# Score products of two heads issued back to back on both halves of the partitions, in two of three attentions of a two-layer trunk

## The diff under test

In attentions 0 and 1 the scores of heads i and i+1 are issued together in even steps, after both banks are free, and VectorE takes both row extremes one behind the other; odd steps issue no scores. Attention 2 keeps one head a step. In attention 0 the order of heads becomes 0, 4, 1, 5, 2, 6, 3, 7, so that each pair has one head on the lower and one on the upper 64 partitions; `column` puts row sums and outputs where they were. Nothing else moves: the same products, of the same sizes, in the same banks.

```diff
+        def column(a, s):
+            return s // 8 * 8 + s % 8 // 2 + 4 * (s % 2) if a == 0 else s
+
         def head0(s):
-            t, h = divmod(s, 8)
+            t, h = divmod(column(0, s), 8)
...
+        def with_scores(a, i):
+            if a == 2:
+                return [i] if i < NS else []
+            return [i, i + 1] if i < NS and i % 2 == 0 else []
...  (ScalarE, attend)
-                                   accum_out=stats[:, 64 + s:65 + s]).then_inc(psA_free, 1)
+                                   accum_out=stats[:, 64 + column(a, s):65 + column(a, s)]).then_inc(psA_free, 1)
...  (TensorE, attend)
-                    if i < NS:
-                        pe.wait_ge(psA_free, f["A"] + (i - 1 if i >= 2 else 0))
-                        q, k, _ = cfg["head"](i)
-                        pe.matmul(score_bank(i)[:, 0:P * len(keys_of(i // 8))], q, k,
+                    for j in with_scores(a, i):
+                        pe.wait_ge(psA_free, f["A"] + (j - 1 if j >= 2 else 0))
+                    for j in with_scores(a, i):
+                        q, k, _ = cfg["head"](j)
+                        pe.matmul(score_bank(j)[:, 0:P * len(keys_of(j // 8))], q, k,
                                   start=True, stop=True).then_inc(psA_full, 1)
...
-                        c = s % cfg["per"] * cfg["n"]
+                        c = column(a, s) % cfg["per"] * cfg["n"]
...  (VectorE, attend)
-                    if i < NS:
-                        n = P * len(keys_of(i // 8))
-                        g = f["A"] + i
-                        dve.wait_ge(psA_full, g + 1)
-                        dve.tensor_reduce(stats[:, 32 + i:33 + i], score_bank(i)[:, 0:n], AX.X,
+                    for j in with_scores(a, i):
+                        n = P * len(keys_of(j // 8))
+                        dve.wait_ge(psA_full, f["A"] + j + 1)
+                        dve.tensor_reduce(stats[:, 32 + j:33 + j], score_bank(j)[:, 0:n], AX.X,
                                           ALU.min).then_inc(bias_ready, 1)
```

## The computation

```python
def attend(q, k, v):                       # per head: softmax(q k^T * scale) v
    s = jnp.einsum("bqhgd,bkhd->bhgqk", qblk, k).astype(jnp.float32) * scale
    p = jax.nn.softmax(s, axis=-1).astype(v.dtype)
    return jnp.einsum("bhgqk,bkhd->bqhgd", p, v)

# layer 0: 8 query heads of 64, 2 key/value heads (4 query heads share one)
a = attend(q, k_all, v_all).reshape(B, S, GQA_HEADS * HEAD_DIM)
# layer 1: 4 differential heads, each two attentions of width 64
o1 = attend(dq[:, :, :, 0:1], k_d[:, :, :, 0], v_d)
o2 = attend(dq[:, :, :, 1:2], k_d[:, :, :, 1], v_d)
od = rms_norm((o1 - lam * o2)[:, :, :, 0], sub_g) * (1.0 - LAMBDA_INIT)
om = attend(q[:, :, :, None], k_m, v_m)[:, :, :, 0]      # 8 heads of 96
# every sub-layer reads modulation vectors m = silu(cond) @ ada_w + ada_b
```

## The kernel as it stood

| what | value |
|---|---|
| median of three runs | 1473.11 us |
| profiled execution, its time / its span | 1476.61 / 1474.7 us |
| mean granted TensorE clock | 0.909 of full |
| TensorE busy | 1316.5 us (89%) |
| VectorE, ScalarE, GpSimd busy | 919.4, 755.2, 225.5 us |
| score products (line 1440), first and last start | 126.6 and 855.3 us |
| line 1406 (modulation blocks), TensorE | 768 instructions, 68.1 us |

### Profiler output for the unedited kernel

The page is one execution under the profiler, slowest core; times in us unless marked ns, Lnnn a source line. Parts: engine busy times, 40 slices in busy tenths (PEclk is TensorE's granted clock), DMA queues, the critical chain, the costliest instruction groups (busy, mean ns, idle before and its releaser), DMA issues.

```text
span 1474.7 us, 19664 instructions
## 1 busy us (share of the span) xinstructions
PE 1316.5 (89%) x7731; PEld 1142.1 (77%) x7731; DVE 919.4 (62%) x1199; ACT 755.2 (51%) x1076; POOL 225.5 (15%) x188
## 2 busy tenths in 40 slices
PE   4798998899999998886984898999999999999995
PEld 1695556799889986884663688889898898898894
DVE  0566686553434344665558543788688788788776
ACT  2445453543223325224444423677677777777773
POOL 0304670200020012000000011002203113113113
PEclk8698589999999998996995797899999999999998
DMA  9834676233444253321751003398899899899882
GB/s 323 212 121 143 200 229 200 86 115 115 128 143 129 94 163 130 115 72 44 262 160 59 1 2 117 122 338 297 282 319 301 280 331 313 286 328 312 285 280 95
DMA packets 178359, 277.66 MB, mean 188 GB/s; under 512 B 7120, under 2 KB 105192, under 8 KB 178264
## 3 DMA queue, kind: packets, MB, share of 16 engines
q1 hardware_dynamic: 176040, 269.87, 55.5%
q0 software_dynamic: 2224, 6.49, 1.5%
HBM read 274.02 MB, written 2.31 MB: 187 GB/s over the span
## 4 chain that ended last, share of the span: by engine, by line
PE 74%; DVE 14%; ACT 5%; issue 4%; DMA 2%; POOL 0%; DVEq 0%; SPq 0%; ACTq 0%
PE psB L1325 5%; PE psB L1327 5%; PE psB L1326 5%; PE psB L1775 4%; PE psB L1777 4%; PE psB L1776 4%; PE psA L1775 3%; PE psA L1777 3%; PE psA L1776 3%; PE psB L1406 3%; PE psA L1440 3%; DVE Wl L2360 3%; PE psA L1325 2%; PE psA L1326 2%; PE psA L1327 2%
## 5 line engine op out<-in xcount | busy, mean ns | idle before, releaser
L2360 DVE TENSOR_TENSOR Wl<-raw,Wh 128x1408 fp32r<-128x1408 f32 (+2 forms) x144 | 248.3, 1743 | 60.5 <-ACT Wh L1225 59.8
L1838 DVE TENSOR_TENSOR Wl<-raw,Wh 128x2048 fp32r<-128x2048 f32 (+4 forms) x64 | 133.9, 2097 | 143.0 <-ACT Wh L926 142.8
L1225 ACT CAST Wh<-raw 128x1408 fp32r<-128x1408 f32 (+2 forms) x144 | 197.8, 1375 | 32.5 <-PE psA L1777 16.5
L926 ACT CAST Wh<-raw 128x2048 fp32r<-128x2048 f32 (+4 forms) x64 | 110.0, 1724 | 136.2 <-PE psB L1549 64.2
L1775 PE MATMUL psA<-Wh,hTh 128*128 128x352 f32 x360 | 119.8, 333 | 0.7 <-ACT hTl L1231 0.7
L1777 PE MATMUL psA<-Wh,hTl 128*128 128x352 f32 x360 | 117.5, 326 | 0.0
L1776 PE MATMUL psA<-Wl,hTh 128*128 128x352 f32 x360 | 117.3, 326 | 0.0
L1325 PE MATMUL psB<-Wh,hTh 128*128 128x256 f32 (+2 forms) x332 | 100.4, 302 | 11.8 <-DVE kv L1946 4.7
L1326 PE MATMUL psB<-Wl,hTh 128*128 128x256 f32 (+2 forms) x332 | 99.2, 299 | 0.0
L1327 PE MATMUL psB<-Wh,hTl 128*128 128x256 f32 (+2 forms) x332 | 99.1, 299 | 0.0
L1406 PE MATMUL psB<-raw,cpad 128*32 128x256 f32 x768 | 68.1, 486 | 16.6 <-DMA raw<-in_l_ada_w 16.1
(11 more groups left out here) (347 smaller groups left out, 3459.0 us busy)
## 6 DMA issues: line engine op xcount, KB each, us to landing
raw<-in_l_moe_w SPq DMA_DIRECT2D x108, 704.0 KB, 5.6
raw<-in_l_ada_w SPq DMA_DIRECT2D x48, 1024.0 KB, 5.2
raw<-in_l_ffn_w SPq DMA_DIRECT2D x28, 1024.0 KB, 5.3
raw<-in_l_moe_w SPq DMA_DIRECT2D x27, 768.0 KB, 6.4
gate_b<-in_l_moe_w SPq DMA_DIRECT2D x18, 768.0 KB, 6.8
gate_b<-in_l_moe_w SPq DMA_DIRECT2D x18, 704.0 KB, 5.7
raw_tail<-in_l_moe_w SPq DMA_DIRECT2D x18, 704.0 KB, 4.9
raw<-in_l_w_in SPq DMA_DIRECT2D x11, 1024.0 KB, 5.3
```

Of the source, the lines that this page charges most:

```text
L926: act.copy(hi_of(u), raw_of(u)).then_inc(hi_ready, 1)
L1225: act.copy(half_of(Wh, h), raw_half(h)).then_inc(half_hi, 1)
L1838: dve.tensor_tensor(lo_of(u), raw_of(u), hi_of(u).bitcast(F32), ALU.subtract).then_inc(lo_ready, 1)
L2360: dve.tensor_tensor(half_of(Wl, h), raw_half(h), half_of(Wh, h).bitcast(F32), ALU.subtract).then_inc(half_lo, 1)
```

## Expected

TensorE was taken to set the pace in attentions 0 and 1 wherever a modulation block lies between steps. Gains of 5 and 2 us in attention 0 and 4 in attention 1 sum to about 11 off: 1462 us, 1454 to 1472.

## On the chip

The kernel now needs 1.2% less time.

The changed kernel took 1463.76 us (median of 4 runs, 1456.49 to 1465.23), against 1474.49 us for the four runs of the kernel before (1472.83 to 1486.20). The ratio on one and the same chip is 0.988, 95% interval 0.984 to 0.992. The two medians lie closer together, 0.993, so the repetition is the firmer figure: on one chip 1459.51 us against 1478.37 us, ratio 0.987 (0.983 to 0.990). The forecast was 1462 us, 1454 to 1472. Its profiled execution has a span of 1460.7 us, 14.0 less than before.

The account below looks back on a forecast made before the run.

Parts of the forecast that it names:

- the overlap it built on: Attentions 0 and 1: the upper head's scores run beside the lower head's, up to 1.6 us a pair at half clock, 0.8 full.
- TensorE bounds both attentions wherever a modulation block lies between the steps: Both changed attentions: TensorE sets the pace there, busy 44.83 of 45 us at half clock, 17.65 of 18 at full.
- A pair costs about one head: Score products of two heads: a pair costs about one head, at worst one and a half; one head's scores take 0.91 us at full clock.
- The wait for both exponentials is hidden except in the first tile, and all of the gain lies on the path: Score pairs: 2.4 us or more of other TensorE work hides the wait; what follows waits for the attention's last heads.
- Attention 1: 8 us at 0.8 a pair, cut to 4 because modulation blocks already arrived at 289 GB/s: Attention 1, twelve pairs: some 8 us, reduced to 4 as queues are 0.89 busy and steps cannot shorten much beyond a tenth.
- Attention 0: 5 us from the half-clock part plus 2 from the rest: Attention 0: about 3.5 half-clock pairs give 5 us; the other pairs, with VectorE's taps before the copy, keep 2 us.
- The rival, a clock that stays at half for some eight steps longer, with 1485 us: Attention 0: emptier array or VectorE waits keep half clock, 2.9 us a step less the 11 gained; slower overall given 0.08.

Follow-up runs that it names:

- the repetition: The changed kernel itself, unaltered, run again beside the kernel before on one chip: 1459.51 us (4 runs), ratio 0.987 (0.983 to 0.990).

## Review

### Why the prediction was right

The time and the direction were right, and so was the overlap it built on. A large part of the gain came by a way that was not named: TensorE spent less time at half clock, even with no overlap. That the time came so near is in part luck. The forecast took 11 us off 1473; measured side by side on one chip, the change took off 18.9 us (1459.51 against 1478.37), and in the profiled executions the two attentions became 16.4 us shorter.

**Main cause of the outcome.** The scores of two heads in one piece shortened both attentions, in two ways. One is overlap: two heads on different 64 partitions take 0.92 us at full clock and 1.65 at half, what one head took; on the same 64 partitions the same pair takes 1.55 and 2.93. With the overlap alone taken away by putting both heads of each pair on the same half, the ratio went from 0.987 to 0.993. In a second pair of kernels, in which VectorE takes each row extreme in its own step, it went from 0.984 to 0.990: about 8 us of 1478. The first pair gives 9 us, but its runs with one half fall into two groups, and the five quickest, 1463 to 1465 us, lie only some 5 us above 0.987 of the time before.

The other way is the granted clock. With both heads on one half, 0.990 to 0.993 of the time before remained, that is, 11 to 15 us were still gained. Steps 8 to 14 of attention 0 (a step is one head) then took 28.2 us instead of 36.8 (with each extreme in its own step; 29.4 without that), and TensorE was busy throughout in both. The granted clock was 0.66 instead of 0.51, and length times clock, an estimate of the work, is 18.6 us against 18.7. In attention 1 the pair of steps 10 and 11 fell from 11.48 us at a clock of 0.85 to 9.03 at 1.00, with overlap or without. That issuing in pairs brings the clock back sooner is what the runs show; why it does is not shown.

**TensorE bounds both attentions wherever a modulation block lies between the steps (right in part).** Before the change it was busy throughout steps 8 to 14 of attention 0. Paired alone, attention 1 gave 12 us by the runs (ratio 0.992), and 9 us of its 84 by the profile. In steps 14 to 22 of attention 0 the convolution taps on VectorE set the pace: with each extreme in its own step they took 32.2 us at full clock with overlap and without, and VectorE was busy 31.2 of them.

**A pair costs about one head (right).** Read from the sixteen modulation passes that ended in 1.07 us; measured 0.92 us for a pair against 0.91 for a head.

**The wait for both exponentials is hidden except in the first tile, and all of the gain lies on the path (right).** That wait shows once, in the first tile, for 1.9 us; the stretch between the two attentions took 431.2 us before and 431.1 after.

**Attention 1: 8 us at 0.8 a pair, cut to 4 because modulation blocks already arrived at 289 GB/s (mis-sized).** The cut is the step that missed: attention 1 gave 9 us. Nor did the 4 follow from the bound given with it, that steps cannot shorten by much more than a tenth: a tenth of 84 us is 8. The queues went on to 295 GB/s at 0.93 busy from 697 to 715 us and to 319 GB/s at 0.97 busy from 712 to 730, steps 8 to 22 became 12% shorter, and no wait for a block shows among TensorE's waits. A limit did exist elsewhere: in every second pair the square root with its two table loads of 1.28 us, and the norm work ahead of the extremes on VectorE, held the pair at 6.95 to 9.0 us with or without overlap. The other pairs gave 0.8 to 1.8 us each. And 4.7 of the 9 us are there with both heads on one half, of which 2.5 in the single pair that before stood at 11.48 us with a spell of half clock in it.

**Attention 0: 5 us from the half-clock part plus 2 from the rest (the sum right by luck, the terms wrong).** The profile gave 7.4. But steps 8 to 14 gave 10.9, not by 1.6 us a pair at a clock that stays (3.5 such pairs are 5.6 us): the clock rose. From 147 to 192 us the granted clock was 0.50 before and 0.85 after; with attention 0 left alone it was 0.52, with it alone paired 0.89. Then steps 14 to 22 lost 5.5 us where a gain of about 1 was forecast. The forecast had a reason (both row extremes now stand ahead of the taps and delay the copy that the value product waits for: that wait rose from 3.6 to 12.0 us), but thought that it would only eat the gain. More taps also fell on GpSimd's adds (39 of 60 took over 0.9 us, against 24), and the clock went to half again between 203 and 216 us. With each extreme taken in its own step the clock stayed full there, steps 14 to 22 took 32.2 us instead of 36.6, and the kernel 1454.8 us where the kernel before took 1479.3.

**The rival, a clock that stays at half for some eight steps longer, with 1485 us (in the typical run only a short spell of it).** It was priced at 2.9 us a step from one step of 3.32 us at full clock; by the pair of 7.2 us around it, it is 2.6. Of the kernel with both heads on one half, three runs in ten came to 1482 to 1486 us at a mean clock of 0.911 to 0.913, and five to 1463 to 1465 at 0.926 or 0.927: the event is real and costs about 20 us. With the two heads overlapped and attention 1 paired as well, none of the eight runs went above 1465.3 us.

**Still open.** Why the clock of both attentions recovers sooner with pairs, and what of the 5.5 us lost in steps 14 to 22 is the clock and what the order of VectorE's work: no run separates these.

### What to carry to other kernels

Products that use half the partitions are worth issuing back to back on alternating halves: here two cost what one did, and the wait for both free banks was hidden by other work but once. Before adding up such a gain, look at each kind of step for the engine that owns it: the overlap gave nothing in steps with a square root and its table loads, nor in those that VectorE's taps held. And set the granted clock of each stretch beside its length, before and after: part of what looks like less work can be the same work at a higher clock. When one engine's work is issued in pairs, keep the followers' work in its own step, or the second piece can delay what the first engine needs next (here that wait grew by 8.4 us; with the extremes moved back the kernel was the fastest, though the clock rose as well).

### What the runs showed of the hardware

- The same 384-column scores of two heads: 0.92 us on two halves of the partitions, 1.55 us on one (full clock); 1.65 and 2.93 us at half clock.
- TensorE busy is no guard against the low level: before, it was busy 44.83 of 45 us with the clock granted at 0.50 throughout. The changed kernel, busy 35.99 of 45 us with more instructions (295 against 230), was granted 0.85.
- The same TensorE work (18.7 us of full clock, an estimate) took 36.8 us at a granted clock of 0.51 and 28.2 at 0.66.
- Three VectorE taps with two inputs in SBUF took 1.76 us where GpSimd's adds overlapped them by 0.4 us at most, 2.58 when adds began 0.9 us after them, and 3.24 when adds were already running.
- With 0.97 of the DMA queues' time taken, at 319 GB/s, TensorE waited for no block.
